# Expert choice cut into nine pieces in place of five, and spread over more pairs of selections

## What was changed

`top16`, which finds the 16 best of a row in five steps, now yields twice inside, and `pick` yields at seven of its own places, where it had four, so that a choice has nine pieces. The tables give the pair of each piece: in the first stretch four pairs for the early choices (as before), six or seven for the others (five before); in the last stretch seven for the first and the last choice and nine for the others (five before). Some starts move by one pair. ScalarE's exponential goes with the sixth piece. No operation is added or left out.

```diff
@@ -459,14 +459,17 @@
         pick_no = {k: j for j, k in enumerate(PICK_ORDER)}
 
         PICK_SLOTS = {}
+        IN_FOUR, IN_SIX = (0, 0, 1, 1, 2, 2, 3, 3, 3), (0, 0, 1, 1, 2, 3, 4, 5, 5)
+        IN_SEVEN, IN_NINE = (0, 1, 2, 3, 3, 4, 5, 6, 6), range(9)
+        GATE_PIECE = 5
         for k, at in zip(C_EARLY, (7, 11, 15, 19)):
-            PICK_SLOTS[k] = [at, at + 1, at + 2, at + 2, at + 3]
-        for k, at in zip(X_PICKS, (70, 87, 95, 104, 111, 118, 125, 132)):
-            PICK_SLOTS[k] = [at + i for i in range(5)]
-        for k, at in zip(C_LATE, (139, 146, 153)):
-            PICK_SLOTS[k] = [at + i for i in range(5)]
+            PICK_SLOTS[k] = [at + i for i in IN_FOUR]
+        for k, at in zip(X_PICKS, (70, 87, 95, 103, 110, 117, 124, 131)):
+            PICK_SLOTS[k] = [at + i for i in (IN_SIX if at < 95 else IN_SEVEN)]
+        for k, at in zip(C_LATE, (140, 147, 154)):
+            PICK_SLOTS[k] = [at + i for i in IN_SEVEN]
         for k, at in zip(LAST_PICKS, (7, 20, 33, 46, 58, 68, 78)):
-            PICK_SLOTS[k] = [FIRST_PAIRS + at + i for i in range(5)]
+            PICK_SLOTS[k] = [FIRST_PAIRS + at + i for i in (IN_SEVEN if at in (7, 78) else IN_NINE)]
 
 
         class Times:
@@ -2069,7 +2072,7 @@
 
             def pick_pieces(keys):
                 for k in keys:
-                    yield PICK_SLOTS[k][2]
+                    yield PICK_SLOTS[k][GATE_PIECE]
                     pick_exp(k)
 
             def reload_piece():
@@ -2878,12 +2881,14 @@
                 for j in rows_:
                     st.do(dve.max_index(index(j)[:, 0:8], values(j)[:, 0:8], source(j)))
                 st.settle()
+                yield
                 for j in rows_:
                     st.do(dve.match_replace(source(j), values(j)[:, 0:8], source(j), NEG))
                 st.settle()
                 for j in rows_:
                     st.do(dve.max(values(j)[:, 8:16], source(j)))
                 st.settle()
+                yield
                 for j in rows_:
                     st.do(dve.max_index(index(j)[:, 8:16], values(j)[:, 8:16], source(j)))
                 st.settle()
@@ -2893,7 +2898,7 @@
                 p, t, q = k
                 l, par, no = p // 2, p % 2, pick_no[k]
                 sc, eqs = sc2[t], eqs2[t]
-                slots = iter(slots or [0] * 5)
+                slots = iter(slots or [0] * 9)
                 yield next(slots)
                 h0, h1 = heads_of(k)
                 nh, nr = h1 - h0, (h1 - h0) * TOPK
@@ -2903,16 +2908,17 @@
                     dve.wait_ge(held_in, 16)
                 if p != 0 or t == 0 or q == 0:
                     dve.wait_ge(score_out, 8 * p + 2 * int(q) + t + 1)
-                top16(lambda j: vals[:, j // 2, j % 2, :], lambda j: vidx[:, j // 2, j % 2, :],
-                      lambda j: sc[:, j, :], range(2 * h0, 2 * h1))
-                yield next(slots)
+                for _ in top16(lambda j: vals[:, j // 2, j % 2, :], lambda j: vidx[:, j // 2, j % 2, :],
+                               lambda j: sc[:, j, :], range(2 * h0, 2 * h1)):
+                    yield next(slots)
                 st.do(dve.tensor_copy(vidx_f[:, h], vidx[:, h]))
                 st.do(dve.tensor_tensor(cand[:, h], vals[:, h, 0, :].unsqueeze(3).to_broadcast([P, nh, TOPK, TOPK]),
                                         vals[:, h, 1, :].unsqueeze(2).to_broadcast([P, nh, TOPK, TOPK]), ALU.add))
                 st.settle()
                 candr = cand.rearrange("p h a b -> p h (a b)")
-                top16(lambda j: top[:, j, :], lambda j: pos[:, j, :], lambda j: candr[:, j, :], range(h0, h1))
                 yield next(slots)
+                for _ in top16(lambda j: top[:, j, :], lambda j: pos[:, j, :], lambda j: candr[:, j, :], range(h0, h1)):
+                    yield next(slots)
 
                 z = zsum[:, h].unsqueeze(2).to_broadcast([P, nh, TOPK])
                 st.do(dve.tensor_copy(zsum[:, h], top[:, h, 0]))
```

## What the kernel has to compute

```python
def peer_ffn(h, wq, subkeys, u, v):
    qr = (h @ wq).reshape(bsz, t, PEER_HEADS, 2, PEER_HALF)
    scores = jnp.einsum('bthpd,hpkd->bthpk', qr, subkeys)
    s1, i1 = lax.top_k(scores[..., 0, :], PEER_TOPK)
    s2, i2 = lax.top_k(scores[..., 1, :], PEER_TOPK)
    cand = (s1[..., :, None] + s2[..., None, :]).reshape(bsz, t, PEER_HEADS, n_cand)
    cidx = (i1[..., :, None] * N_KEYS + i2[..., None, :]).reshape(bsz, t, PEER_HEADS, n_cand)
    top, pos = lax.top_k(cand, PEER_TOPK)
    eidx = jnp.take_along_axis(cidx, pos, axis=-1)
    gate = jax.nn.softmax(top, axis=-1)
    ...
        act = jax.nn.gelu(jnp.einsum('ted,td->te', u[ek], hk), approximate=False)
        return jnp.einsum('te,ted->td', gk * act, v[ek])
```

## Baseline

| | us |
|---|---|
| median of 3 runs | 3626.86 (3624.41 to 3631.42) |
| profiled execution, its time | 3627.02 |
| profiled execution, its span | 3625.2 |
| VectorE busy | 2644.2 (73%) |
| TensorE matmul busy | 2789.5 (77%) |
| indirect gathers | 728 issues listed, 813.02 MB, 56.8% of the 16 DMA engines' span |
| DVE idle before the dots, for gathers | 159.8 and 170.8 |

### Profiler output for the unedited kernel

One profiled execution on the slowest core, in us unless ns is written; L12 is line 12 of the kernel. 1 busy time (PEld: TensorE's weight loads), 2 busy tenths in 40 slices (PEclk: granted clock), 3 DMA queues, 4 the chain that ended last, 5 costly groups with the idle time before them and its releaser, 6 DMA issues.

```text
span 3625.2 us, 36870 instructions
## 1 busy us (share of the span) xinstructions
PE 2789.5 (77%) x13426; PEld 1760.0 (49%) x13426; DVE 2644.2 (73%) x5391; ACT 764.6 (21%) x1536; POOL 954.0 (26%) x809
## 2 busy tenths in 40 slices
PE   6997699766877665676995886555577498998898
PEld 5876367432442222232771663211133275978596
DVE  4556968878778886767688668999987855546653
ACT  3111210110111110111111311111111144544263
POOL 0002223333333333444233024355344300000000
PEclk8999899887999998888997987867688699999999
DMA  8967789899998899999899779999999854545554
GB/s 301 369 237 305 308 323 388 314 398 351 375 379 341 342 343 363 412 357 377 345 373 392 258 275 401 393 363 368 385 393 420 351 215 152 192 164 202 180 197 151
DMA packets 278313, 1155.84 MB, mean 319 GB/s; under 512 B 20127, under 2 KB 21344, under 8 KB 179392
## 3 DMA queue, kind: packets, MB, share of 16 engines
q0 software_dynamic: 113344, 813.02, 56.8%
q1 hardware_dynamic: 163064, 334.76, 25.2%
q10 hardware_dynamic: 1736, 5.90, 0.4%
HBM read 1149.48 MB, written 4.13 MB: 318 GB/s over the span
## 4 chain that ended last, share of the span: by engine, by line
PE 42%; DVE 30%; DMA 19%; issue 5%; ACT 2%; POOL 1%; SPq 1%; POOLq 0%; ACTq 0%; DVEq 0%
DMA arena<-in_peer_uv,arena 14%; DVE arena L3007 10%; PE ps L1471 8%; PE ps L1388 5%; PE ps L1033 5%; PE ps L1035 5%; PE ps L1034 5%; DVE arena L3031 3%; PE ps L1435 2%; PE ps L1300 2%; PE ps L1237 1%; PE ps L1545 1%; DVE arena L3017 1%; DVE arena L2879 1%; DVE arena L2882 1%
## 5 line engine op out<-in xcount | busy, mean ns | idle before, releaser
L1471 PE MATMUL ps<-arena 128*128 128x512 f32 x1912 | 1117.1, 727 | 565.4 <-DVE arena L3017 552.2
L3338 POOL DMA_INDIRECT arena<-in_peer_uv,arena x728 | 879.7, 1208 | 1468.3 <-PE ps L1471 890.7
L1471 PEld LDWEIGHTS ps<-arena 128*128 128x128 f32 x1912 | 406.7, 226 | 1196.7 <-DVE arena L3017 784.6
L3007 DVE CUSTOM_DVE_ANT_0 arena<-arena,hA 128x1024 f32<-128x1024 f32 x472 | 566.1, 1221 | 164.2 <-DMA arena<-in_peer_uv,arena 159.8
L2086 ACT ACTIVATE arena<-arena 128x1 f32<-128x1 f32 x768 | 154.9, 203 | 2008.7 <-DVE arena L3007 2007.5
L3007 DVE CUSTOM_DVE_ANT_0 arena<-arena,hB 128x1024 f32<-128x1024 f32 x256 | 309.0, 1223 | 172.7 <-DMA arena<-in_peer_uv,arena 170.8
L2470 DVE TENSOR_TENSOR w_lo<-ring,w_hi 128x1024 fp32r<-128x1024 f32 x220 | 265.0, 1223 | 153.0 <-ACT w_hi L1862 147.1
L3031 DVE SCALAR_TENSOR_TENSOR arena<-arena 128x1024 f32<-128x1024 f32 x246 | 314.3, 1278 | 0.9 <-DVE arena L3031 0.5
L1033 PE MATMUL ps<-hT_hi,w_hi 128*128 128x256 f32 x992 | 286.7, 289 | 15.0 <-DVE hT_lo L2478 14.7
L1035 PE MATMUL ps<-hT_hi,w_lo 128*128 128x256 f32 x992 | 283.6, 286 | 0.0
L1034 PE MATMUL ps<-hT_lo,w_hi 128*128 128x256 f32 x992 | 282.4, 285 | 0.0
(11 more groups left out here) (358 smaller groups left out, 3398.2 us busy)
## 6 DMA issues: line engine op xcount, KB each, us to landing
arena<-in_w_mod SPq DMA_DIRECT2D x52, 1024.0 KB, 9.1
ring<-in_w_in SPq DMA_DIRECT2D x16, 2048.0 KB, 14.6
ring<-in_w_mlp_in SPq DMA_DIRECT2D x64, 512.0 KB, 5.7
ring<-in_w_mlp_out SPq DMA_DIRECT2D x64, 512.0 KB, 5.8
ring<-in_peer_wq SPq DMA_DIRECT2D x12, 2048.0 KB, 15.1
ring<-in_w_in SPq DMA_DIRECT2D x44, 512.0 KB, 7.5
hA<-in_w_mod SPq DMA_DIRECT2D x13, 1024.0 KB, 10.5
ring<-in_attn_w_qkv SPq DMA_DIRECT2D x24, 512.0 KB, 6.4
```

The source lines that it names most:

```text
L1471: mm = pe.matmul(ps[:, 6 + c, :], place(j)[:, 0:P], place(j)[:, D + c * CW:D + (c + 1) * CW], start=start, stop=stop)
L3007: dve.tensor_tensor_reduce(row, row, peer_buf[p][:, t, :], 1.0, 0.0, ALU.mult, ALU.add, dots[:, column(j):column(j) + 1]).then_inc(dot_don ...
L3338: pool.indirect_dma_start(place(j), None, A["peer_uv"], at).then_inc(uv_full[slot_of[j]], 16)
```

## Forecast, written ahead of the run

Gathers and VectorE were taken to bound the kernel in turns where choices run, gathers alone where few do. 3627 less 15 (first stretch) less 1 plus 1 (last stretch) gave 3612 us, 8 times in 10 between 3598 and 3627.

## Timing with the edit

The kernel now needs 1.1% less time.

The changed kernel takes 3585.49 us (median of 4 runs, 3579.94 to 3593.23) against 3625.86 us before: a ratio of 0.9892, 95% interval 0.9876 to 0.9908, which is 40 us less. 3612 us was forecast, with a range down to 3598.

A forecast was written before the change was run, and what follows sets the result against it.

The forecast's parts named there:

- lumps of VectorE: Choices of the first stretch: two pieces of about 5.3 us each hold up dots, free slots late and drain the gathers.
- nothing from the last stretch: Last stretch: VectorE's summed work sets the pace whatever its order; 1 us gained, taken back by a later first choice.
- The late end of its first choice: Last stretch: first choice ends two pairs later, three before its first use, delaying a gather or two by some 2 us.
- nothing from the early four choices: First stretch: the early four choices keep four pairs, so nothing was counted for them.
- the term for the first stretch: Choices of the first stretch: halved lumps and seven pairs make the load nearly even, gaining 15 us.
- The room: First stretch: the smaller of VectorE's 39.8 us of waiting in 300 and the missing DMA share, 33 us.
- missing DMA share: First stretch: the part of the DMA rate left unused, about 0.11 of 300 us, 33 us.
- under half: First stretch: part of the room taken as gain, 15 us, since small gaps and uneven pairs remain.
- the big lumps: First stretch: the change halves the two big lumps and gives the choice seven pairs, so the load becomes nearly even.

## Review

### Why the prediction was right in its cause and wrong in its size

**The main cause.** Each choice of experts is about 17 us of VectorE work between the dots. From pair 92 to pair 164 of the first stretch, nine choices follow each other, most of them seven pairs apart, and the six slots let gathers run only three pairs ahead. Before, a choice put 5.3 and 5.2 us on two pairs next to each other (two lumps), 3.0, 2.2 and 1.4 us on the next three, and nothing on the last two. The slots emptied behind it, GpSimd had nothing to issue, and the two free pairs then ran at the pace of fresh gathers and not at VectorE's. Spread over seven pairs, VectorE waited 34.4 us for gathers there and not 84.3, with 368 us busy both times; the stretch took 419.5 us and not 463.8. The kernels between them fall in line: with lumps near the old ones at the new starts VectorE waited 85.9 us for gathers and the stretch took 468.5, with nine pieces on five pairs 71.6 and 449.8, with big lumps set apart 58.0 and 435.5. Mean time from one pair to the next, over five choices (pairs 104 to 138 before, 103 to 137 in the others), from the pair with the first piece on (worked out from the starts of the dots):

| | pair 1 | 2 | 3 | 4 | 5 | 6 | 7 | sum |
|---|---|---|---|---|---|---|---|---|
| before | 9.9 | 8.3 | 5.9 | 5.1 | 4.4 | 4.3 | 6.6 | 44.6 |
| nine pieces, spread | 5.5 | 5.7 | 5.6 | 7.2 | 4.9 | 5.5 | 6.5 | 40.9 |
| old big lumps, a free pair between | 10.1 | 3.2 | 8.8 | 2.9 | 5.9 | 5.5 | 5.6 | 41.9 |
| old lumps, half gathers, six slots | 10.3 | 8.4 | 5.3 | 5.1 | 4.2 | 3.2 | 4.4 | 40.9 |
| old lumps, half gathers, eight slots | 9.6 | 8.5 | 5.3 | 5.1 | 4.2 | 3.2 | 3.2 | 39.0 |

A pair without a piece can pass in about 3 us. After the two lumps of the kernel before it takes 4.3 and 6.6, as the gathers that it needs were issued late; with cheaper gathers and more slots it reaches 3.2 again.

**Right: the place and the kind of the loss.** The prediction named lumps of VectorE that free slots late and let gathers drain, in the choices of the first stretch. With these choices put back into lumps near the old ones, on five pairs, and all else left changed, the kernel took 3630.54 us against 3623.52 before: all of the gain went, and 7 us more.

**Right: nothing from the last stretch.** It was counted as 1 us gained and 1 lost, since VectorE is busy 94.54 us of 100 from 2400 to 2500 us. With the last stretch back in its old form the kernel took 3584.75 us, as the changed kernel does (3585.49). The late end of its first choice did not show.

**Right: nothing from the early four choices.** At pair 60, with these behind it, the changed kernel was 1.5 us ahead, at pair 80 2.4 us.

**Wrong: the term for the first stretch, 15 us; it measured 44.** Two errors in one step. The room was read from 300 us of the trace, as the smaller of 39.8 us of waiting and 33 us of missing DMA share, but the choices that gain span the 464 us from pair 92 to 164, where VectorE waited 84.3 us. And of the 33 us "under half" was taken, as a guess without a row; 49.9 of the 84.3 us went, or 59%. A bound was at hand: the 368.8 us that VectorE is busy in these 72 pairs, and the 10.7 us of its idle time that no wait for gathers explains (95.0 less 84.3), make 379.5 us. The time, 419.5, is about half way to it from 463.8. VectorE's sum is not the only pace that is left: the DMA share of the changed stretch is 0.98, and with the same spread pieces and gathers of half the bytes the stretch took 397.6 us.

**Wrong in its stress: the big lumps.** The prediction put halving the two lumps first and the spread over seven pairs second, in one sum. With nine pieces laid on five pairs the kernel took 3616.89 us, 7 us gained; with the big lumps kept and only set apart over seven pairs, 3602.93 us, 21 gained; the changed kernel has both, and 38. Against the lumps at the same starts (3630.54 us) these are 14, 28 and 45. The spread is the larger part, and finer pieces add to it. How many pairs' work has to be summed is not settled: the heaviest three pairs running carry some 11.5 us of a choice in both kernels between, and yet they are 14 us apart; over five pairs it is 17.1 us with the pieces on five and 13.6 with the lumps apart.

**Incomplete: the DMA rate as the other limit.** The prediction took the missing DMA share as a cap on the room. It is none: 8% was missing of the 463.8 us, 37 us, and 44.3 were gained; the DMA engines' busy time in the stretch itself fell, from 0.92 of 463.8 to 0.98 of 419.5 us (427 to 411). With gathers of half the bytes (DMA share 0.65) the old lumps still cost 31 us in the whole kernel, 3458.72 against 3427.37 us. With eight slots in place of six they cost 10 (3425.00 against 3415.11). So the loss is in good part one of look-ahead: a gather's whole round trip, of which the transfer is a part. The bytes count too: in the stretch the price of the lumps was 49.0 us with whole gathers and 24.0 with half. More slots were run with half gathers alone, so that they would do the same for the real kernel is argued. With the pieces spread, the median time from issue to landing was 8.7 us with 1 MB and still 5.4 us with half:

```profile
arena<-in_peer_uv,arena POOLq DMA_INDIRECT x728, 8.7
```

```profile
arena<-in_peer_uv,arena POOLq DMA_INDIRECT x728, 5.4
```

The Trainium skill (page "DMA: Bandwidth & Descriptors", section "Anatomy of one DMA — SWDGE (gpsimd) path") says that about 2 us of each such transfer don't depend on its size; the two medians agree in kind, as halving the bytes took 38% off and not half, though they hold time in the queue as well.

**TensorE's clock is not the main cause, but may add.** Before, the matmuls of a pair could take 6.68 us in place of 3.70, with the granted clock at 0.50 from 1176 to 1182 us, the lower of its two levels of 1.2 and 2.4 GHz. TensorE had been idle for 3.12 us before, as the dots of that pair waited for gathers:

```profile
1169.73 3.70 PE L1471 MATMUL ps<-arena 128*128 128x512 f32 x8 [0.93 <-DVE arena L3017]
1176.55 6.68 PE L1471 MATMUL ps<-arena 128*128 128x512 f32 x8 [3.12 <-DVE arena L3017]
```

The change raised the mean of the stretch from 0.90 to 0.93 and took 13.8 us off TensorE's busy time for v rows (300.0 to 286.2). But with the big lumps set apart the stretch was 28 us shorter at 0.90, and with nine pieces on five pairs 14 us shorter at 0.89. How much of the rest passes through the clock stays open.

### What to carry to other kernels

When one engine holds extra work beside a stream of transfers with few slots, compare what that engine gets on neighbouring steps with the look-ahead (slots over uses per step), and spread the extra work over its whole spacing first; cutting it finer on as many steps as before brought 7 us where the spread of uncut lumps brought 21 (14 and 28 against lumps at the same starts). The room is the stream's waiting time over the whole stretch that the change reaches, step by step and not in a convenient window. One more step of look-ahead can take much of a lump's price: with gathers of half the bytes it brought 34 us with the lumps and 12 without.

### What was not expected

Halving the bytes of the gathers took less than a third off the price of the lumps over the whole kernel, 31 us with half the bytes against 45 with whole gathers (3630.54 against 3585.49, not measured together), and half of it in the stretch, though the DMA engines then had a third of that stretch free. And the DMA share looks nearly full before (0.92 over the stretch) although 84 us of waiting for gathers lay in it: the share of one window of 6 us fell to 0.42, and the mean hides it. After the change the share of the stretch is 0.98, and still 34 us of such waiting are in it.
